# Down matrices of a mixture of experts issued from ScalarE's queue instead of the sync engine's

**Profiler page.** How to read it: one execution, slowest core, us unless ns; L and a number is a source line. 1 busy time by engine, 2 the same in 40 slices (tenths; PEclk the granted TensorE clock), 3 DMA queues, 4 the chain that set the end, 5 groups by cost and what they waited for, 6 DMA issues and landing times.

```text
span 1708.1 us, 22140 instructions
## 1 busy us (share of the span) xinstructions
PE 1590.2 (93%) x8462; PEld 905.8 (53%) x8462; DVE 746.3 (44%) x1886; ACT 217.9 (13%) x485; POOL 247.2 (14%) x365
## 2 busy tenths in 40 slices
PE   6999999799989998799999999999999999999997
PEld 5877777577767785344444344344434434434334
DVE  6699999766653213133232232233223223223223
ACT  2010121433330001000000000000000000000002
POOL 1166665433300000000000000000000000000000
PEclk9999999899997998799999999999999999999999
DMA  9434333434416844299999999999999999999991
GB/s 278 154 99 148 99 102 132 137 103 155 136 41 192 319 148 174 93 417 419 414 411 421 407 402 429 395 409 427 416 403 421 418 400 405 414 409 399 422 388 61
DMA packets 117341, 496.18 MB, mean 290 GB/s; under 512 B 11596, under 2 KB 87580, under 8 KB 90916
## 3 DMA queue, kind: packets, MB, share of 16 engines
q1 hardware_dynamic: 112532, 489.16, 73.3%
q0 software_dynamic: 3040, 5.64, 1.3%
q10 hardware_dynamic: 1712, 0.61, 0.2%
HBM read 499.12 MB, written 9.50 MB: 298 GB/s over the span
## 4 chain that ended last, share of the span: by engine, by line
PE 40%; DMA 25%; DVE 2%; ACT 1%; SPq 1%; issue 1%; DVEq 0%; ACTq 0%; POOLq 0%
DMA arena<-in_w_up_dram 20%; PE banks L1276 13%; PE banks L1343 8%; PE banks L1218 7%; DMA ring<-in_w_up_dram 5%; PE banks L1291 3%; PE banks L1262 2%; PE banks L1264 1%; PE banks L927 1%; PE banks L1323 1%; ACT early L778 1%; DVE early L1896 1%; SPq L434 1%; PE banks L1248 1%; PE banks L1185 0%
## 5 line engine op out<-in xcount | busy, mean ns | idle before, releaser
L1870 DVE TENSOR_TENSOR arena<-arena,banks 128x280 f32<-128x280 f32 x496 | 187.8, 441 | 237.3 <-PE banks L1291 234.4
L1276 PE MATMUL banks<-ring,arena 128*64 128x512 f32 x1024 | 234.6, 606 | 21.4 <-DMA ring<-in_w_up_dram 21.4
L1276 PE MATMUL banks<-arena 128*64 128x512 f32 x1024 | 229.6, 595 | 9.7 <-DMA arena<-in_w_up_dram 8.9
L1343 PE MATMUL banks<-ring,ones_upper 128*64 128x512 f32 x1024 | 232.0, 601 | 0.5 <-ACT ones_upper L780 0.5
L882 POOL DMA_INDIRECT arena<-x_rows,idx_tok x34 | 32.0, 941 | 1075.3 <-DVE idx_tok L1854 1075.3
L957 PE MATMUL banks<-arena,ring 128*128 128x280 f32 x768 | 186.1, 401 | 1.1 <-DVE arena L1422 1.1
L957 PEld LDWEIGHTS banks<-arena,ring 128*128 128x128 f32 x768 | 144.3, 190 | 41.1 <-issue 7.7
L1276 PEld LDWEIGHTS banks<-ring,arena 128*64 128x64 f32 x1024 | 75.2, 139 | 163.0 <-issue 162.9
L1291 PE MATMUL banks<-arena 64*128 64x280 f32 x992 | 150.6, 422 | 0.7
L1276 PEld LDWEIGHTS banks<-arena 128*64 128x64 f32 x1024 | 72.4, 137 | 147.9 <-issue 146.9
L1343 PEld LDWEIGHTS banks<-ring,ones_upper 128*64 128x64 f32 x1024 | 69.7, 137 | 134.1 <-issue 131.6
(11 more groups left out here) (343 smaller groups left out, 1666.8 us busy)
## 6 DMA issues: line engine op xcount, KB each, us to landing
ring<-in_w_down_dram SPq DMA_DIRECT2D x64, 2048.0 KB, 18.2
arena<-in_w_gate_dram SPq DMA_DIRECT2D x32, 2048.0 KB, 26.2
arena<-in_w_up_dram SPq DMA_DIRECT2D x32, 2048.0 KB, 30.7
ring<-in_w_gate_dram SPq DMA_DIRECT2D x32, 2048.0 KB, 25.4
ring<-in_w_up_dram SPq DMA_DIRECT2D x32, 2048.0 KB, 29.8
ring<-in_w_in_dram SPq DMA_DIRECT2D x20, 2048.0 KB, 8.6
ring<-in_w_out_dram SPq DMA_DIRECT2D x8, 2048.0 KB, 11.5
ring<-in_s_w_glu_dram SPq DMA_DIRECT2D x2, 2048.0 KB, 8.5
```

The costliest lines, as they stand in the source:

```text
L1276: ins = pe.matmul(PB[b][at:at + CAP, :], xgT[:, k, b * CAP:(b + 1) * CAP], slot(s, KD // 2)[:, kk, :], start=(k == 0), stop=(k == KD - 1))
L1343: ins = pe.matmul(PB[2 + cc // 2][at:at + CAP, :], hT[:, f, :], slot(DOWN[half], KF // 2)[:, k, cc * 512:(cc + 1) * 512], start=(f == 0), ...
L1870: TTo(accT[:, k, :], accT[:, k, :], c_bank(s, h, b)[:, 0:T], ALU.add).then_inc(acc_added, 1)
```

**Old kernel.**

- median of 3 runs: 1715.93 us (1710.71 to 1716.57)
- the profiled execution: time, span: 1709.94 us, 1708.1 us
- TensorE matmul busy: 1590.2 us (93%)
- VectorE, ScalarE, GpSimd busy: 746.3, 217.9, 247.2 us
- read from memory: 499.12 MB, 73.3% of the 16 DMA engines' span on the one queue of the weights
- chain that ended last: PE 40%, DMA 25%
- down transfers (64): issue to landing, median: 18.2 us
- gate transfers, up transfers: the same: 25.4 to 26.2 us, 29.8 to 30.7 us

**Computes.**

```
def _hier_moe(x, w_coarse, b_coarse, w_fine, b_fine, w_gate, w_up, w_down):
    ...
    gate = jnp.zeros((n, N_EXPERTS), f32).at[jnp.arange(n)[:, None], eidx].add(wt)
    hg = jnp.einsum('nd,edf->nef', xs, w_gate)
    hu = jnp.einsum('nd,edf->nef', xs, w_up)
    act = jax.nn.silu(hg) * hu * gate.astype(x.dtype)[:, :, None]
    out = jnp.einsum('nef,efd->nd', act, w_down)
    return out.reshape(b, t, d).astype(x.dtype)
```

**Change tried.** The sync engine no longer issues the down loads, nor waits for their slots. ScalarE issues both halves on its own queue at the head of the stage of the same expert, behind one wait for the whole down product of the stage before. The down halves of expert 0 stay where they were, ahead of the loop.

```
             def round_loads(R):
 
-                def down(x, e):
-                    for h in range(2):
-                        sp.wait_ge(down_done, x * 2 + (h - 1))
-                        load_down(e, h)
-
-                if is_first(R):
-                    down(1, 1)
                 with sp.Fori(1 if is_first(R) else 0, NE // 2) as i:
                     for b in range(2):
                         x = i * 2 + (R * NE + b)
                         for q in range(4):
                             sp.wait_ge(gate_up_done, x * 2 + (q // 2 - 3))
                             load_gate_up(i * 2 + b, b, q)
-                        down(x, i * 2 + b)
...
             def stage_act(R, i, b):
                 x = i * 2 + (R * NE + b)
+                if not first_stage(R, i, b):
+                    act.wait_ge(down_done, x * 2)
+                    for h in range(2):
+                        half, s = FH // 2, DOWN[h]
+                        src = t["w_down"][0][bass.ds(i * 2 + b, 1), h * half:(h + 1) * half, :]
+                        act.dma_start(slot(s, KF // 2), src.rearrange("a (p k) n -> p (a k) n", p=P)) \
+                            .then_inc(slot_loaded[s], 16)
                 act.wait_ge(gate_up_done, x * 2 + 2)
```

**Forecast.** Transfers were taken to bound the expert stages, so only the earlier start counted: 17 us less 2 us for the last expert, 1715.9 - 15 = about 1701 us, range 1685 to 1717.

**After the run.** The kernel now needs 0.71% more time.

The kernel became slower: 1727.38 us (median of 11 runs, 1719.78 to 1732.48) against 1715.04 us for the kernel before; the ratio is 1.0071 with a 95% interval of 1.0055 to 1.0086, some 12 us. The profiled execution took 1729.58 us (span 1727.8). Of its distance to the profiled execution of before, 6.6 us lie ahead of the first expert stage (TensorE waits 5.6 us for a first load of the input projection). The stages themselves, from their start to the end of the span, took 13.0 us longer (1021.8 against 1008.8 us).

The account below looks back on a forecast made before the run.

Parts of the forecast that it names:

- the late issue: ScalarE issues down loads about 4 us later (first half) and 1 us later (second); short issuing, mostly idle engine, no price.
- transfers bound the expert stages: 32 expert stages, 850 to 1650 us: DMA engines never idle at 412 GB/s, TensorE works 758.6 of 800 us.
- the transfers of expert 2 start some 20 us earlier: First expert stages: gate load no longer waits behind a down slot; saturation begins at about 707 instead of 724, 17 us earlier.
- the 15 us that it was to bring: Whole kernel: 17 us from earlier saturation less 2 us for the last expert, 1715.9 to about 1701 us.
- The deduction for the last expert: Last expert: its down load shares the engines with its gate and up; 2 us taken off the 17 us.
- the long stretch: 850 to 1650 us: same bytes at 412 GB/s, earlier issue alone brings nothing; two queues may shift the rate, 1% about 9 us.
- The other side that was named: Down loads behind deeper gate/up backlog land late: 2 us in each of 31 stages, less 30.3, about 1748 us; slower 0.13.

**Why the prediction was wrong.**

**The main cause.** The change made the kernel 0.71% slower because the down halves, issued by ScalarE only when the whole down product of the expert before is done, land too late for TensorE in the even stages, in which GpSimd also gathers the token rows of the next two experts. It waited 37.0 us for them, in 12 stages, up to 5.0 us each. Both the late issue and the gathers are needed. With each half issued by ScalarE as soon as its slot was free, and the gathers as they were, no wait for a down matrix was left and the changed kernel took 1711.2 us instead of 1727.4 (0.9972 of before). With the late issue kept and the gathers alone moved behind the down load of the even expert, 4.0 us of these waits were left and it took 1705.9 us (0.9929). With gathers that move no rows both kernels took the same time, 1674.2 and 1673.0 us. In the kernel before, with its one queue, the same move of the gathers won nothing (1718.8 us, 1.0025 of before).

In the transfers the loss shows as a rate of 406 instead of 411 GB/s between 850 and 1600 us, in two places of each pair of stages. From 14 to 2 us ahead of the pair's first gather, around the start of the even stage, the engines moved 407 instead of 420 GB/s and were partly without work (share 0.98); from 2 to 20 us behind that gather they moved 368 instead of 374 GB/s, and a gather took 12.5 us to land instead of 9.3. The first loss, about 0.16 MB a pair, is gone in both kernels that cure the waits (427 GB/s or more everywhere outside the stretch behind the gathers); the second, about 0.12 MB, is not (364 with each half issued when its slot is free, 370 with the gathers moved). That TensorE's waits make the engines run dry, because it frees the slots of gate and up later, fits this but is argued, not shown. The second queue as such costs little, as far as one comparison shows: with one queue and the same early order of gate and up the kernel took 1708.7 us, 2.5 us less than with two queues and each half issued when its slot is free.

The Trainium skill ("DMA: Bandwidth & Descriptors", section "Queues, rings and completion order") says that each DMA engine goes round the queues that have work for it, a packet at a time. The trace fits as far as it goes: both weight queues move bytes in the same stretch (from 1118 to 1120 us 188 GB/s on the sync engine's and 238 on ScalarE's); the trace doesn't show the order of the turns. In the stage with gathers the second down half took 26.6 us, in the one without 23.0 us.

**Right: transfers bound the expert stages.** From 850 to 1650 us the DMA share was 1.01 before and 1.00 after, with TensorE at work for 758.6 and 752.4 of 800 us. In the changed kernel this holds less strictly: ahead of the gathers the engines were partly without work.

**Right: the transfers of expert 2 start some 20 us earlier.** The gate load went out 0.2 us after its slot came free, where it had been 21.0 us. The forecast had counted 17 us for it, from 724 to 707 us, since the engines were to start on a down load a little sooner than on the gate. With one queue and the same early order the kernel took 1708.7 us (0.9943 of before), so the early start has its worth.

**Too large: the 15 us that it was to bring.** The one-queue kernel won about 9 us. The deduction for the last expert was 2 us; in it the engines were nearly dry already at 1640 to 1645 us (share 0.09), in the changed kernel at 1655 to 1670 us (0.08, 0.57, 0.00): gate and up, no longer held back, were all there, and the last down load can't start before the stage ahead of it is done. Part of a head start is handed back where the stream ends.

**The step that failed: the late issue was put at nothing, and the long stretch was left as it was.** The forecast said that ScalarE would issue the first half about 4 us and the second about 1 us later, gave this no price in its sum, kept 412 GB/s for two queues, with a shift of it in the width of the range only (9 us for one per cent), and left the gathers out. Measured, issuing the halves when their slots are free instead gives some 16 us back (1727.4 to 1711.2 us). The rate fell by 1.2% between 850 and 1600 us (411 to 406 GB/s), that is 750 x 5 / 411 = 9 us there. Counted by pairs of stages, the 14 pairs between the gathers at 774.1 and 1650.4 us took 876.3 us, and the same 14 pairs 864.5 us before: 11.8 of the 13.0 us by which the stages are longer. That, and the dry engines at the end, took more than the early start gave. The gathers move little (4.37 MB from 750 to 1600 us, beside some 342 MB of weights).

**The other side that was named: down loads that land too late.** It was half right, and nearer to the cause than the forecast. The 30.3 us of waits for up vanished, as it said, and waits for down of 37.0 us came; it had put 2 us into each of 31 stages and 1748 us. Only even stages waited, 12 of them: they hold the gathers, and TensorE wants the second half 24.1 us after its issue there, against 26.1 us in an odd stage. The reason it gave, a deeper backlog of gate and up, isn't borne out: with gate and up issued no earlier than before the kernel still took 1730.5 us (1.0065), and with gate and up issued only after the down load had landed 1728.1 us (1.0059). Both runs also kept the engines less busy (401 and 404 GB/s from 850 to 1600 us), so a small part of the backlog isn't excluded. Nor is the late issue enough by itself: with the down loads issued as late as in the changed kernel, but the gathers out of their way, 4.0 us of waits for down were left.

**What stays open.** Why engines that are all reported busy move less behind a gather, and somewhat less beside two weight queues than beside one (364 to 370 against 374 to 376 GB/s), isn't shown; the records give shares and landings, not what an engine does between packets. Nor is it settled how much of the loss comes from the gathers following each other at 6 us, and how much from their place beside the down load of the even expert: issued together near that place, the first of them 6 us later, the changed kernel took 1710.3 us (0.9966), together and behind the load 1705.9 us (0.9929). The stretches ahead of and behind the gathers are averages of one profiled execution of each kernel.

**What to carry to other kernels.**

Before moving a load to another engine's queue, list what that engine waits for ahead of the issue, and how many microseconds TensorE leaves between issue and use in the tightest stage. Here a load issued 1 to 4 us later came 2 to 5 us too late, but only in the stages in which a small irregular transfer was in flight. Two repairs kept the split: issuing each half when its slot is free (0.3% faster than before instead of 0.7% slower), or moving the irregular transfer by half a stage (0.7% faster). A DMA share near 1.00 over a long stretch can hide stretches in which the engines are partly without work, so look at windows of a few microseconds around the waits. An earlier issue counts for what it wins at the start less what runs dry at the end.

**What the runs showed of the hardware.**

A row gather cost far more here than its bytes. Without rows the kernel before fell from 1717.7 to 1673.0 us, 44.7 us for 17 pairs of gathers, 2.6 us a pair; a pair moves 4.37 / 14 = 0.31 MB, which at 411 GB/s is 0.8 us. Without rows TensorE bounds the stages (739 of 750 us), so the transfers may have won more than that.

One wait in the middle of a product also cost clock. The granted clock in the changed kernel, around the first wait for a down half:

```profile
909.00:913.00 4.00, 0.00 (x0) 0.00 (x0) 0.00 (x0) 0.00 (x0) 0.00 (x0) 0.73 1.01 381
913.00:919.00 6.00, 5.84 (x18) 1.89 (x20) 0.00 (x0) 0.00 (x0) 0.00 (x0) 0.61 1.01 429
919.00:926.00 7.00, 7.00 (x36) 2.15 (x32) 0.43 (x1) 1.09 (x2) 0.00 (x0) 1.00 0.99 414
```

TensorE stood without work for 4.5 us. From 910.8 to 917.6 us the granted clock was 0.50, the lower of its two levels (1.2 instead of 2.4 GHz), and the second half of the down product, which began at 913.16, took 5.86 us instead of 3.65. After the wait of 2.50 us in stage 14 it took 3.65 us.
